# A two-layer hybrid trunk: block-wise waits in the out-projection, and a new order of work in the scan's chunks

## What was changed

Four things change. (1) `out_proj` no longer waits for the last turned block before its first tile; each token block waits for its own. The turn of block 22 moves into attention's steps, that of block 23 behind the fourth tile of the out-projection, and tiles 4 and 5 wait until attention's output banks are read. (2) The last four tiles of the attention gate use other banks, and the scan's first state and off-diagonal products wait for the copy of their own bank only. (3) The two exponentials of a chunk's decays become one over two banks. (4) In each chunk TensorE does states and off-diagonal products ahead of the next chunk's scores, and ScalarE does the copies of an older chunk ahead of the squares, the decays between logarithm and exponential of the norm, and the normalisation last.

```diff
-        czb = (3, 7, 5, 1, 0, 2)
+        def czb(i):
+            return (3, 7, 5, 1, 0, 2)[i % 6] if i < 12 else (7, 3, 5, 2)[i - 12]
+        czb_of = [czb(i) for i in range(16)]
...
+                if h == 5 and s == 17:
+                    x = ("t", 22)
...
             def decays(l, c):                                    # TensorE
                 for hb in range(2):
                     n = 2 * c + hb
-                    if n >= 2:
-                        on.wait_ge(*dl_ok.at(l, n - 2))
+                    if c >= 1:
+                        on.wait_ge(*dl_ok.at(l, c - 1))
...
                 def chunk(c):
-                    on.wait_ge(*(y_dve.at(l, c - 1, "S") if c else cz_act.at(l, 15)))
+                    on.wait_ge(*(y_dve.at(l, c - 1, "S") if c else cz_act.at(l, 12)))
...
+                        if c == 1:
+                            on.wait_ge(*cz_act.at(l, 14))
...
+                    if c + 1 < 16:
+                        group_scores(l, c + 1)
                     on.wait_ge(*mt_ok.at(l, c))
...
                 for c in range(16):
-                    if c + 1 < 16:
-                        group_scores(l, c + 1)
-                    if c < 16:
-                        chunk(c)
-                    if c + 2 < 16:
+                    if c == 0:
+                        decays(l, 2)
+                    chunk(c)
+                    if 1 <= c < 14:
                         decays(l, c + 2)
...
-                turn(22)
-                turn(23)
...
             def out_proj(l):
-                on.wait_ge(*yt_ok.at(l, 23))
...
+                        if i in (4, 5):
+                            on.wait_ge(*yc_ok.at(l, 18 + i, "n"))
                         if i >= 6:
                             on.wait_ge(*o_dve.at(l, i - 6))
+                        if dc == 0:
+                            on.wait_ge(*yt_ok.at(l, 20 + tb))
...
+                        if i == 3:
+                            turn(l, 23)
...
             def decays(l, c):                                    # ScalarE
-                for hb in range(2):
...
-                    act.activation(out=MY["dL%d" % (c % 2)][:, hb * 384:(hb + 1) * 384], in_=ps[n % 2][:, 0:384],
-                                   func=AF.Exp).then_inc(*dl_ok.did(l, n))
+                act.activation(out=MY["dL%d" % (c % 2)].rearrange("p (b n) -> p b n", b=2),
+                               in_=psa[:, 0:1024].rearrange("p (b n) -> p b n", b=2)[:, :, 0:384],
+                               func=AF.Exp).then_inc(*dl_ok.did(l, c))
...
             def ssd(l):                                          # ScalarE
                 for c in range(19):
                     k = c - 1
+                    if 0 <= c - 4 < 16:
+                        for j in range(3):
+                            out(l, c - 4, j)
...                                                              # squares of chunk k
-                    if 0 <= c - 4 < 16:
-                        out(l, c - 4, 0)
...                                                              # logarithm of chunk k
-                    if 0 <= c - 4 < 16:
-                        out(l, c - 4, 1)
+                    if c + 2 < 16:
+                        decays(l, c + 2)
...                                                              # exponential of chunk k
-                    if 0 <= c - 4 < 16:
-                        out(l, c - 4, 2)
-                    ...                                          # normalisation of chunk k
-                    if c + 2 < 16:
-                        decays(l, c + 2)
...                                                              # values
+                    ...                                          # normalisation of chunk k
```

More of the change, by code:

```diff
@@ L315, in WD1 @@
             return (D1a if kc < 4 else D1b)[:, kc % 4 * 512 + c0:kc % 4 * 512 + c0 + 128]
-        czb = (3, 7, 5, 1, 0, 2)
+        def czb(i):
+            return (3, 7, 5, 1, 0, 2)[i % 6] if i < 12 else (7, 3, 5, 2)[i - 12]
+        czb_of = [czb(i) for i in range(16)]
+        czb_free = [max([j for j in range(i) if czb_of[j] == czb_of[i]], default=None) for i in range(16)]
         def turn_bank(c):
@@ L370, in build @@
         preps = [("k", 0, 0), ("k", 0, 1), ("k", 0, 2), ("k", 0, 3), ("q", 0), ("q", 1)]
-        sides = preps + [x for p in range(len(P)) for x in side_at(P[p][0], place[p])] + [("t", 22), ("t", 23)]
+        sides = preps + [x for p in range(len(P)) for x in side_at(P[p][0], place[p])] + [("t", 23)]
         assert sorted(x[1] for x in sides if x[0] == "q") == list(range(24)) and sum(x[0] == "k" for x in sides) == 24
@@ L568, in ssd @@
                         values(kt)
-                on.wait_ge(*dl_ok.at(l, 31))
+                on.wait_ge(*dl_ok.at(l, 15))
                 scores_qk(l, 0)
@@ L627, in lora @@
                         decays(l, 1)
-                        on.wait_ge(*dl_ok.at(l, 3))
-                    if i >= 6:
-                        on.wait_ge(*cz_act.at(l, i - 6))
+                        on.wait_ge(*dl_ok.at(l, 1))
+                    if czb_free[i] is not None:
+                        on.wait_ge(*cz_act.at(l, czb_free[i]))
                     for kc in range(8):
-                        ins = pe.matmul(ps[czb[i % 6]][:, 0:384], lhsT=XN(i // 4, kc, (i % 4) * 128, 128),
+                        ins = pe.matmul(ps[czb_of[i]][:, 0:384], lhsT=XN(i // 4, kc, (i % 4) * 128, 128),
                                         rhs=W(CW, kc, 0, 384), start=kc == 0, stop=kc == 7)
@@ L694, in pv @@
                     ins.then_inc(*pv_mm.did(l, p))
[L696 to L703, removed]
                 for p in range(len(P)):
@@ L717, in attention @@
                         if x[0] == "t":
-                            turn(x[1])
+                            turn(l, x[1])
                         else:
@@ L722, in attention, with turn @@
                         turn1(l, 15)
-                turn(22)
-                turn(23)
+            def turn(l, bi):
+                h, qb = blocks[bi]
+                on.wait_ge(*yc_ok.at(l, bi))
+                side_free(l, ("t", bi))
+                for t in range(4):
+                    ins = pe.transpose(out=psh[6][:, t * 128:(t + 1) * 128], in_=ytok(qb, t), identity=ident_b)
+                ins.then_inc(*tr_mm.did(l, bi))
             def out_proj(l):
-                on.wait_ge(*yt_ok.at(l, 23))
                 on.wait_ge(*load_ring[D0].at(l, "D0"))
@@ L842, in decays @@
             def decays(l, c):
-                for hb in range(2):
[L844 to L849, removed]
-                    act.activation(out=MY["dL%d" % (c % 2)][:, hb * 384:(hb + 1) * 384], in_=ps[n % 2][:, 0:384],
-                                   func=AF.Exp).then_inc(*dl_ok.did(l, n))
+                on.wait_ge(*dm_mm.at(l, 2 * c + 1))
+                if c == 1:
+                    on.wait_ge(*c_dve.at(l, 3, "kv"))
+                if c >= 2:
+                    on.wait_ge(*mt_ok.at(l, c - 2))
+                act.activation(out=MY["dL%d" % (c % 2)].rearrange("p (b n) -> p b n", b=2),
+                               in_=psa[:, 0:1024].rearrange("p (b n) -> p b n", b=2)[:, :, 0:384],
+                               func=AF.Exp).then_inc(*dl_ok.did(l, c))
             def probs(l, p):
@@ L900, in ssd @@
                                        in_=ps[2][:, 0:384].rearrange("p (h e) -> p h e", e=64), func=AF.Copy).then_inc(*v_act.did(l, kt))
+                    if 0 <= k < 16:
+                        on.wait_ge(*gn_act.at(l, k, "rs"))
+                        for g in range(2):
+                            act.activation(out=y[:, g * 192:(g + 1) * 192], in_=y[:, g * 192:(g + 1) * 192], func=AF.Copy,
+                                           scale=rs[:, g:g + 1]).then_inc(*(gn_act.did(l, k) if g else gn_act.did(l, k, 0)))
                     if c in (16, 17):
@@ L940, in lora @@
                     on.wait_ge(*cz_mm.at(l, i // 4 * 4 + 3))
-                    act.activation(out=sz(i), in_=ps[czb[i % 6]][:, 0:384], func=AF.Silu).then_inc(*cz_act.did(l, i))
+                    act.activation(out=sz(i), in_=ps[czb_of[i]][:, 0:384], func=AF.Silu).then_inc(*cz_act.did(l, i))
             def attention(l):
@@ L1096, in decayed @@
             def decayed(l, c):
-                on.wait_ge(*dl_ok.at(l, 2 * c + 1))
+                on.wait_ge(*dl_ok.at(l, c))
                 on.wait_ge(*cb_mm.at(l, c))
@@ L1207, in first, with turn @@
                                     in_=ps[6][64:128, :]).then_inc(*prep_ok.did(l, *x))
+            def turn(l, bi):
+                h, qb = blocks[bi]
+                on.wait_ge(*tr_mm.at(l, bi))
+                dve.tensor_copy(out=YT(5 + h // 2, qb * 512, 512), in_=psh[6][:, 0:512]).then_inc(*yt_ok.did(l, bi))
             def attention(l):
@@ L1230, in finish @@
                                       in1=szs(qb)[:, :, h * 64:(h + 1) * 64], op=ALU.mult).then_inc(*yc_ok.did(l, bi))
[L1232 to L1235, removed]
```

## The computation

```python
def hybrid_layer(x, ...):                    # SEQ 2048, D_MODEL 1024, DEPTH 2
    h = rmsnorm(x, norm_g)
    proj = jnp.einsum('bsd,dc->bsc', h, w_in)
    (a_h, a_b, a_c, a_z, s_z, s_x, s_b, s_c, s_dt, c_qa, c_kv, c_kr, c_z) = jnp.split(proj, split_at, axis=-1)
    y_a = short_conv_branch(a_h, a_b, a_c, a_z, conv_a_w)
    y_b = ssd_branch(...)                    # 6 heads x 64, 2 groups, state 128
    y_c = mla_branch(...)                    # 6 heads, causal, times silu(c_z)
    y = jnp.concatenate([y_a, y_b, y_c], axis=-1)
    return x + jnp.einsum('bsm,md->bsd', y, w_out)

# inside ssd_branch, per chunk of 128 tokens
    scores = jnp.einsum('bclhn,bcshn->bhcls', cc, bc) * segsum_exp(a_cs)
    y_diag = jnp.einsum('bhcls,bcshp->bclhp', scores, xd)
    states = jnp.einsum('bclhn,bhcl,bclhp->bchpn', bc, decay_states, xd)
    carry  = carry * chunk_decay + states                    # sequential over chunks
    y_off  = jnp.einsum('bclhn,bchpn,bhcl->bclhp', cc, prev, jnp.exp(a_cs))
    y = y_diag + y_off + xh * d_skip
    g = (y * silu(s_z));  g = g * rsqrt(mean(g * g, per group) + eps) * norm_g
```

## Where the time went without the edit

| what | value |
|---|---|
| median of 3 runs | 962.83 us (960.03 to 975.49) |
| the profiled execution's own time | 960.17 us |
| its span | 958.6 us |
| TensorE busy | 818.3 us (85%) |
| ScalarE busy | 599.0 us (62%) |
| VectorE busy | 574.2 us (60%) |
| GpSimd busy | 174.9 us (18%) |
| chain of waits that ended last, by engine | PE 65%, ACT 11%, DVE 10%, issue 8%, DMA 3%, POOL 2% |
| first layer's scan and attention | scan from about 256 us to 322 us, attention from there to about 430 us |

### One profiled run, no edit

The page is one execution under the profiler, slowest core; times in us unless marked ns, Lnnn a source line. Parts: engine busy times, 40 slices in busy tenths (PEclk is TensorE's granted clock), DMA queues, the critical chain, the costliest instruction groups (busy, mean ns, idle before and its releaser), DMA issues.

```text
span 958.6 us, 17878 instructions; the slowest of 8 cores (953.6 to 958.6 us)
## 1 busy us (share of the span) xinstructions
PE 818.3 (85%) x5968; PEld 443.9 (46%) x5968; DVE 574.2 (60%) x894; ACT 599.0 (62%) x1118; POOL 174.9 (18%) x196
## 2 busy tenths in 40 slices
PE   1789979998864799989999997999886689998995
PEld 0244445543443566654445444553444456665442
DVE  0499755855399356543657475676459825553376
ACT  2561466665489899982432145676559989997332
POOL 1020000037575200001000000005856510000000
PEclk9999989999979799998999999999988779999998
DMA  8983202200000394009560220220000059100045
GB/s 178 256 119 52 34 1 39 34 23 1 1 1 1 79 226 139 3 1 179 180 154 1 34 33 1 40 34 22 1 1 1 2 119 251 73 2 2 1 169 183
DMA packets 46211, 64.00 MB, mean 67 GB/s; under 512 B 5318, under 2 KB 25338, under 8 KB 46042
## 3 DMA queue, kind: packets, MB, share of 16 engines
q1 hardware_dynamic: 25034, 43.52, 14.7%
q0 software_dynamic: 20224, 18.99, 14.1%
q10 hardware_dynamic: 864, 0.35, 0.2%
HBM read 64.74 MB, written 17.45 MB: 86 GB/s over the span
## 4 chain that ended last, share of the span: by engine, by line
PE 65%; ACT 11%; DVE 10%; issue 8%; DMA 3%; POOL 2%; DVEq 0%; ACTq 0%; POOLq 0%
PE psa L381 20%; PE psa L736 11%; PE psa L672 9%; PE psa L632 4%; PE psa L692 4%; PE psa L497 4%; DMA ring<-w_in 3%; PE psa L400 2%; PE psa L389 2%; PE psa L655 2%; DVE scr_sb L1049 2%; ACT xn_sb L858 1%; DVE xn_sb L1200 1%; PE psa L660 1%; ACT yT_sb L874 1%
## 5 line engine op out<-in xcount | busy, mean ns | idle before, releaser
L381 PE MATMUL psa<-xn_sb,ring 128*128 128x512 bf16 (+1 forms) x1112 | 253.1, 385 | 1.8 <-ACT scr_sb L809 1.8
L381 PEld LDWEIGHTS psa<-xn_sb,ring 128*128 128x128 bf16 (+1 forms) x1112 | 110.1, 100 | 133.7 <-issue 13.5
L858 ACT ACTIVATE xn_sb<-psa 128x1024 bf16<-128x1024 f32 (+2 forms) x160 | 138.4, 895 | 6.9 <-PE psa L692 2.4
L763 ACT ACTIVATE xn_sb<-xT_sb 128x512 bf16<-128x512 f32 x96 | 58.9, 627 | 103.8 <-DVE xT_sb L1257 87.0
L1049 DVE SCALAR_TENSOR_TENSOR scr_sb<-scr_sb,vec_sb 128x1024 f32<-128x1024 f32 x72 | 92.1, 1283 | 36.2 <-ACT scr_sb L809 30.9
L1291 POOL DMA_DIRECT2D ring<-w_in x14 | 12.5, 894 | 475.0 <-PE psa L381 226.7
L1257 DVE TENSOR_TENSOR xT_sb<-xT_sb,psa 128x512 f32<-128x512 f32 x64 | 43.9, 685 | 58.1 <-PE psa L736 58.1
L858 ACT ACTIVATE ring<-psa 128x1024 bf16<-128x1024 f32 (+1 forms) x80 | 71.5, 894 | 4.0 <-PE psa L692 1.6
L672 PE MATMUL psa<-xn_sb,scr_sb 128*128 128x512 bf16 (+1 forms) x240 | 67.7, 363 | 4.0 <-ACT xn_sb L858 1.4
L672 PE MATMUL psa<-xn_sb,ring 128*128 128x512 bf16 (+1 forms) x240 | 64.3, 346 | 4.6 <-DVE xn_sb L1200 1.8
L1006 DVE SCALAR_TENSOR_TENSOR xn_sb<-xT_sb,vec_sb,scr_sb 128x512 bf16<-128x512 f32 x64 | 43.8, 747 | 32.6 <-ACT scr_sb L772 32.6
(11 more groups left out here) (182 smaller groups left out, 1530.7 us busy)
## 6 DMA issues: line engine op xcount, KB each, us to landing
xT_sb<-xT SPq DMA_DIRECT2D x64, 256.0 KB, 13.6
x1T<-xT_sb SPq DMA_DIRECT2D x32, 256.0 KB, 4.5
xT_sb<-x1T SPq DMA_DIRECT2D x32, 256.0 KB, 15.4
outT<-xT_sb SPq DMA_DIRECT2D x32, 256.0 KB, 2.5
ring<-w_in POOLq DMA_DIRECT2D x6, 1024.0 KB, 18.8
ring<-w_in POOLq DMA_DIRECT2D x6, 768.0 KB, 7.5
ring<-w_out POOLq DMA_DIRECT2D x2, 1024.0 KB, 20.7
scr_sb<-w_out POOLq DMA_DIRECT2D x4, 512.0 KB, 28.8
```

The costliest lines, as they stand in the source:

```text
L381: ins = pe.matmul(ps[psi][0:m, :], lhsT=W(s, kc, c0, m), rhs=XN(tb, kc), start=kc == 0, stop=kc == 7)
L763: act.activation(out=XN(tb, c), in_=XT(c, tb * 512, 512), func=AF.Square).then_inc(*sq_ok.did(n, tb, c))
L858: act.activation(out=PT(p)[:, 0:w], in_=psa[:, scores_in(p):scores_in(p) + w], func=AF.Exp, scale=scale).then_inc(*p_act.did(l, p))
```

## A guess before measuring

The prediction took later scan chunks to be limited by ScalarE, issued almost back to back, and the projection behind attention by TensorE. Its terms, 5 + 2 + 6.4 + 2.6 = 16 us, gave 946 us, range 936 to 957 us.

## Timing with the edit

Change in run time: -1.2%.

| | before | after |
|---|---|---|
| comparable runs | 960.03 to 962.83 us | 950.50 and 950.87 us |
| the profiled execution's own time | 960.17 us | 950.87 us |
| its span (slowest core) | 958.6 us | 949.3 us |
| spans of the 8 cores, mean | 955.7 us | 943.2 us |

The ratio of the times is 0.9884, with a 95% interval of 0.9844 to 0.9923: faster by 1.2%. The forecast was 946 us, within 936 to 957.

The account below looks back on a forecast made before the run.

Parts of the forecast that it names:

- The waits at the end of attention: Before the out-projection, some 3.2 us after the last attention work: this wait goes, 6.4 us in two layers.
- The slow start of the out-projection: Out-projection's first 12 matmuls, 0.44 us each at the lower clock: perhaps half the loss goes, 2.6 us in two layers.
- The scan's head: TensorE's 1.34 us wait for the last gate copies shortens, as the state bank comes first: about 1.1 us per layer, 2 us.
- The scan's chunks: Scan chunks fall to 3.55 us: 5 x 0.33 + 10 x 0.09 = 2.6 us per layer, 5 us in two.
- The way to slower: ScalarE's new order exposes squares-to-logarithm latency, 0.4 us more per chunk: about 969 us; slower by over 2% 0.05.

## Review

### Why the prediction was right in direction, and 5 us short

The main cause: the change took 6.4 us of TensorE's waiting at the end of attention (two layers together) and 3.6 us of slow start behind it, and those lie on the path, as the projections behind them are bound by TensorE. The out-projection's part alone gave a ratio of 0.9912. The scan gave about 6 us more on the mean of the cores. Then some 3 us came back as a longer front of the second layer (the work between the first out-projection and the second scan), which the prediction had counted as fixed. It foresaw 946 us; the kernel took 950.5 to 950.9 us, 1.2% less than before. Taken by stretches, the 16 us that it added up were all found (6.4 + 3.6 + 1.9 + 4.3 = 16.2 us on the mean of the cores); that the sum agrees so well is partly luck, as one term was too small, one too large, and that of the chunks had the wrong reasons.

- **The waits at the end of attention (6.4 us foreseen).** Measured 6.4 us: 6.48 us fall to 0.06 us. Right.
- **The slow start of the out-projection (half of 5.2 us foreseen).** Measured 3.6 us: most of the first dozen matmuls took 0.44 us each, at the lower clock level, after TensorE had stood idle for 1.53 and 0.89 us; without the idle time they take 0.22 us on every core. The slow start was smaller than 5.2 us on the mean, as on some cores the first few matmuls still ran at 0.21 us, but all of it went, not half. The term was too small.
- **The scan's head (2 us foreseen).** Measured 1.9 us.
- **The scan's chunks (5 us foreseen).** Measured 4.3 us up to the first attention product, so the size was nearly right, but the reasons were wrong, and the size is luck. The prediction gave the first chunks 0.33 us each for VectorE's idle time. That idle time did go, but four of the five stayed at 3.88 us: four GpSimd operations on the last chunks' inputs run there, and VectorE's cast of the state ends some 0.22 us after each of them, before and after the change. Starting earlier, it only took longer, 0.82 us in place of 0.57 (0.35 us where no such operation runs). With the four operations moved to later chunks the long chunks moved along. The prediction also gave the middle chunks 0.09 us each on ScalarE. VectorE's chunk did fall to 3.41 us, but ScalarE's, which sets the end, is 3.65 us as before: before, it stood 0.05 to 0.07 us a chunk for GpSimd; now it doesn't, but the logarithm starts 0.31 us after the last read of the squares' sum began, with no copy in between to fill that. With one of the three copies left out the scan ended 2 us earlier in each layer, and with TensorE's old order of scores and states it ended at the same time as with the new one. What was won, by ScalarE's timeline, lies at the scan's edges (core 0, first layer: first to second squares 5.06 us to 4.68, last two chunks 3.85 and 4.09 us to 3.39 and 3.38) and in the second layer, where middle chunks of 3.5 to 4.5 us became an even 3.66. As TensorE's order of scores and states did not matter to the scan's end, ScalarE's part of the change is left as the source; whether the copies' place or the merged exponential did it was not tried apart.
- **What the prediction left out.** It took all other stretches to be fixed. In the second layer's front the granted clock now fell to its lower level two times more on six of eight cores, at the end of 128 products of six columns and again in the low-rank projections, a fall between them that every core has lasted twice as long there, and the front grew from 210.9 to 213.9 us on the mean. With four redundant matmuls ahead of the first out-projection, which make all that follows 0.86 us later, the first fall was gone on all cores, the front was back at 211.5 us, and the kernel took 944.6 to 947.0 us, ratio 0.9836. In all the traces the front goes by these falls: 210.4 to 211.1 us on cores without an extra one, 212.1 to 212.7 us with the first alone, 214.7 to 215.0 us with all. So it was not contention but the clock, and when it fell hung on the moment at which those products came. The Trainium skill's page "TensorE: Matmul & The Clock Gate", section "What's actually happening", says that the clock is set by how busy TensorE has lately been and is checked on a schedule of its own, which doesn't start anew with the kernel. The traces agree as far as the same stage fell on some cores and not on others (front 210.67 and 214.95 us); how busy TensorE was does not show in the profile's busy time, which is 30.00 us of 30 on cores that fell and 29.82 us on one that did not.
- **The way to slower.** The prediction feared that the latency between squares and logarithm would make each chunk 0.4 us longer. It is there, but cost ScalarE no more than the waits that it lost.
- **Slowest core and mean.** The mean span fell by 12.5 us, the slowest core's by 9.3 us (958.6 to 949.3 us): the slowest core after the change has the falls in the second front, 4.5 us more there than the slowest core of before, and a first front that is 1.7 us longer (256.95 and 255.28 us). That first front, which the change doesn't touch, differs from core to core by 7 to 8 us in both kernels; why is open.

### What to carry to other kernels

A wait that holds a whole stage for its last input is worth most where the stage behind it is bound by the engine that waits, and the idle time costs twice when the clock falls with it: 6.4 us of waits came with 3.6 us of slow products. In a loop that goes around several engines, look for the engine without idle time in the rows after the change too: taking VectorE's wait away moved its chunk from 3.64 to 3.41 us and the end of the scan not at all, as ScalarE stayed at 3.65 us. An idle time can also merely change its place: in the first chunks VectorE stopped waiting for TensorE, met GpSimd's operation earlier, and ended no earlier. And a gain of 1% should be told by stretches, not by the total: an untouched stage gave 3 us back by its place in time alone, and four matmuls whose result is overwritten brought most of them home.

### What the runs showed of the hardware that was not expected

- The clock fell at the end of a stage in which TensorE shows no pause (128 products of six columns in 3.38 us, and 30.00 us busy of 30 in the window on most cores that fell), on six of eight cores; the same stage 0.86 us later fell on none. With TensorE's old order in the chunk, with one copy left out and with GpSimd's operations moved, each of which changes the time before this stage, it fell on three, one and seven cores.
- VectorE's cast of 128x384 from float32 to bfloat16, both in SBUF, takes 0.35 us alone, 0.57 us when a GpSimd operation of 0.83 us has begun 0.47 us ahead of it, and 0.82 us when it has begun 0.23 us ahead; it ends 0.21 to 0.23 us after that operation, in each of the four chunks that have one. The Trainium skill's page "SBUF — State Buffer", section "SBUF: two separate sides", says that GpSimd and VectorE, when its instruction is in a mode with two ports, share a pair of ports that one of them holds for a whole instruction while the other is blocked. The runs agree, since the long cast follows the end of the GpSimd operation and moved with these operations; in which mode the cast ran no trace shows.
- On ScalarE one exponential of 128x768 took 0.81 us and let the next instruction begin 0.70 us after its own start (285.92 to 286.62, after the change); of two of 128x384 the first began 0.74 us ahead of what followed them (286.90 to 287.64, before). Merging them saved 0.04 us.
